# Splitting weights for fp32r products: GpSimd's share of the low parts goes to VectorE

## What was changed

POOL makes no low parts any more. DVE makes the low parts of all pieces, in the order of the list, and they are counted on one semaphore. What POOL did before the tail stays.

```diff
-POOL_LO = [w for w in range(TAIL_W, len(W_ITEMS)) if w % 3 == 0]
-LO_NUMBER = {}
-for _w in range(len(W_ITEMS)):
-    LO_NUMBER[_w] = (_w in POOL_LO, sum((v in POOL_LO) == (_w in POOL_LO) for v in range(_w + 1)))
...
         def lo_wait(eng, w):
 
-            on_pool, n = LO_NUMBER[w]
-            eng.wait_ge(S["pool_lo"] if on_pool else S["piece_lo"], n)
+            eng.wait_ge(S["piece_lo"], w + 1)
...
-                def pool_split(w):
-                    pool.wait_ge(S["piece_hi"], w + 1)
-                    raw, _ = raw_piece(POSITION[W_ITEMS[w]])
-                    nc.gpsimd.tensor_tensor(slot_lo[w_slot(w)], raw, slot_hi[w_slot(w)].bitcast(F32), ALU.subtract
-                                            ).then_inc(S["pool_lo"], 1)
...
-                for w in POOL_LO:
-                    pool_split(w)
-
...
                     w = W_INDEX[ITEMS[p]]
-                    if w in POOL_LO:
-                        return
                     dve.wait_ge(S["piece_hi"], w + 1)
```

More of the change, by code:

```diff
@@ L434, in build @@
             var_summed var_ready std_ready r_small r_spread r_ready t_ready h_hi_ready h_lo_ready ada_summed row_copied row_folded row_mod flw_ready
-            flw_split flw_low open_hi_ready open_used start_lo k1_saved piece_hi piece_used piece_lo pool_lo gate_added gate_summed gate_read
+            flw_split flw_low open_hi_ready open_used start_lo k1_saved piece_hi piece_used piece_lo gate_added gate_summed gate_read
             flog_done q_ready fg_step cum_cleared k_hi_ready k_ready vt_ready v_turned v_hi_ready
```

## The program it belongs to

```python
ada = c @ w_ada + b_ada;  shift, scale, gate = split(ada, 3)
h = layer_norm(x) * (1 + scale) + shift
proj = h @ w_in         # q, k, v of both attentions, forget and output gates, m_fox, m_swa
y_fox = (o_fox * silu(g_fox)) @ w_br_fox
y_swa = (o_swa * silu(g_swa)) @ w_br_swa
merged = sigmoid(m_fox) * y_fox + sigmoid(m_swa) * y_swa
sub = merged @ w_out
x = layer_norm(2 ** 0.25 * x + gate * sub) * ln_g + ln_b
```

## The kernel as it stood

| what | value |
|---|---|
| three runs of the kernel | 920.47, 922.06, 923.85 us, median 922.06 |
| the profiled execution | 922.18 us |
| its span on the slowest core (core 1) | 920.6 us |
| spans of the 8 cores | 910.7 to 920.6 us |
| PE busy on core 1 | 845.5 us, 92% |
| DVE busy | 552.6 us, 60% |
| ACT busy | 428.2 us, 47% |
| POOL busy | 72.5 us, 8% |

### Its profile

One profiled execution on the slowest core, in us unless ns is written; L12 is line 12 of the kernel. 1 busy time (PEld: TensorE's weight loads), 2 busy tenths in 40 slices (PEclk: granted clock), 3 DMA queues, 4 the chain that ended last, 5 costly groups with the idle time before them and its releaser, 6 DMA issues.

```text
span 920.6 us, 14254 instructions; the slowest of 8 cores (910.7 to 920.6 us)
## 1 busy us (share of the span) xinstructions
PE 845.5 (92%) x4332; PEld 652.7 (71%) x4332; DVE 552.6 (60%) x803; ACT 428.2 (47%) x722; POOL 72.5 (8%) x71
## 2 busy tenths in 40 slices
PE   3889999988999999999999899999999999898883
PEld 1366666666778887777787687878787888686662
DVE  3546665356553346676566556765665453688996
ACT  2522322243553345545445445555545553567761
POOL 1000000000000000000000000000000000355651
PEclk9989999989999999999999999999999999999997
DMA  7999976325445346776666476857576456999971
GB/s 219 334 332 334 305 239 207 117 94 180 138 137 162 106 156 191 234 204 206 194 219 217 154 213 215 244 181 229 181 238 203 150 162 218 323 318 317 338 243 46
DMA packets 52202, 195.58 MB, mean 212 GB/s; under 512 B 6160, under 2 KB 8856, under 8 KB 49824
## 3 DMA queue, kind: packets, MB, share of 16 engines
q1 hardware_dynamic: 44096, 181.52, 62.5%
q10 hardware_dynamic: 8032, 13.15, 4.3%
HBM read 188.88 MB, written 5.77 MB: 211 GB/s over the span
## 4 chain that ended last, share of the span: by engine, by line
PE 70%; DVE 10%; DMA 9%; issue 5%; ACT 4%; SPq 1%; DVEq 0%; ACTq 0%
PE units L1283 31%; PE own_bank L1272 6%; PE own_bank L1274 5%; PE own_bank L1273 5%; DMA w_raw<-w_main 5%; DVE w_lo L915 3%; PE turn_bank L1297 3%; DMA x_raw<-x_turned 3%; PE units L1272 2%; PE units L1274 2%; PE units L1273 2%; ACT w_hi L629 2%; DMA ada_ring<-w_ada_tiles 1%; PE score_banks L1267 1%; PE own_bank L1283 1%
## 5 line engine op out<-in xcount | busy, mean ns | idle before, releaser
L915 DVE TENSOR_TENSOR w_lo<-w_raw,w_hi 128x512 fp32r<-128x512 f32 x333 | 223.3, 695 | 186.6 <-ACT w_hi L629 185.5
L629 ACT CAST w_hi<-w_raw 128x512 fp32r<-128x512 f32 x335 | 199.0, 621 | 212.1 <-PE units L1283 101.0
L1283 PE MATMUL units<-h_hi,w_hi 128*128 128x512 f32 x480 | 157.2, 409 | 4.7 <-DVE w_lo L915 2.7
L1283 PE MATMUL units<-h_lo,w_hi 128*128 128x512 f32 x480 | 152.5, 399 | 0.0
L1283 PE MATMUL units<-h_hi,w_lo 128*128 128x512 f32 x480 | 152.1, 398 | 0.0
L1272 PE MATMUL own_bank<-w_hi,h_hi 128*128 128x512 f32 (+1 forms) x288 | 115.9, 402 | 19.0 <-DVE w_lo L915 17.6
L1273 PE MATMUL own_bank<-w_lo,h_hi 128*128 128x512 f32 (+1 forms) x288 | 111.4, 387 | 0.0
L1274 PE MATMUL own_bank<-w_hi,h_lo 128*128 128x512 f32 (+1 forms) x288 | 111.3, 387 | 0.0
L1283 PEld LDWEIGHTS units<-h_lo,w_hi 128*128 128x128 f32 x480 | 91.4, 190 | 22.3
L1283 PEld LDWEIGHTS units<-h_hi,w_lo 128*128 128x128 f32 x480 | 91.0, 190 | 22.3
L1283 PEld LDWEIGHTS units<-h_hi,w_hi 128*128 128x128 f32 x480 | 87.6, 191 | 23.9 <-issue 6.2
(11 more groups left out here) (279 smaller groups left out, 1202.7 us busy)
## 6 DMA issues: line engine op xcount, KB each, us to landing
w_raw<-w_main SPq DMA_DIRECT2D x208, 512.0 KB, 4.6
late_f<-w_main SPq DMA_DIRECT2D x50, 512.0 KB, 14.1
ada_ring<-w_ada_tiles SPq DMA_DIRECT2D x11, 2048.0 KB, 16.9
ada_more<-w_ada_tiles SPq DMA_DIRECT2D x5, 2048.0 KB, 17.5
x_raw<-x_turned SPq DMA_DIRECT2D x8, 1024.0 KB, 17.5
staged<-staging ACTq DMA_DIRECT2D x18, 256.0 KB, 2.4
w_raw<-w_start SPq DMA_DIRECT2D x8, 384.0 KB, 19.1
late_f<-staged ACTq DMA_DIRECT2D x12, 256.0 KB, 14.0
```

The source lines that it names most:

```text
L629: nc.scalar.copy(slot_hi[w_slot(w)], raw).then_inc(S["piece_hi"], 1)
L915: tt(slot_lo[w_slot(w)], raw, slot_hi[w_slot(w)].bitcast(F32), ALU.subtract).then_inc(S["piece_lo"], 1)
L1283: last = mm(banks[a], w, h[:, k, halves[a]], start=(k == 0 and part == 0), stop=(stop and part == 2))
```

## On the chip

Faster: a run takes 0.67% less time than it did.

The changed kernel takes 915.33 us, the kernel before, timed beside it, 921.56 us. The ratio is 0.9933 with a 95% interval of 0.9916 to 0.9951, which on 922.06 us is 6.2 us less (4.5 to 7.7). That is faster, and beyond the 0.3% that can be told from no change. The forecast was 4.7 us less. In some executions the cores of one die (0 to 3 or 4 to 7), or of both, have a lower granted clock and take some per cent longer, whatever the kernel; all comparisons here are between the other executions.

What follows compares the result with a forecast made beforehand. In w_out's product DVE and the saturated weight stream were taken to bound the kernel, with PE waiting. Between DVE's time (3.2 us) and the chain (6.1), 4.7 was taken: 922.1 - 4.7 = 917.4 us, range 914.0 to 921.0.

Steps and rivals of the forecast that it cites:

- POOL's reads hold DVE up: Tail: a DVE operation with both inputs in SBUF stands still until POOL's split ends; 1.78 us instead of 0.68.
- First way, DVE's time: Product with w_out, 850 to 888.9 us: DVE needs 29.6 us instead of 32.8, a gain of 3.2 us.
- Second way, the chain: End of w_out's product: following loads, splits and z_out in DVE's order, PE ends at 900.3 against 906.45, 6.1 us less.
- The choice between the two: Tail: a value between 3.2 and 6.1 us, nearer the middle, was taken as the gain: 4.7 us.
- PE stall ... near 1 us or gone: Before piece (out,2,7) in w_out's product: PE's stall of 3.4 us shrinks to near 1 us or vanishes.
- ACT waiting for DMA later than 881: w_out's product: ACT's waits for weight loads occur later than 881 us; the last one cited before was at 881.26.
- DVE still over nine tenths busy from 850 to 880: w_out's product: DVE stays over nine tenths busy, with 0.60 us from split to split.
- Core 1 remains the slowest: Whole kernel: the other cores gain as much or more, so core 1 should still end last.
- Down to the weight stream: Rival, tail: the last load is the bound, PE ends at 898.4, 8.0 us less, 914.1 us; chance 0.17.
- No gain: Rival, tail: splits queue in DVE or stand alone at about 0.67 us; gain 0 to 2 us, 920 to 922; chance 0.15.
- the sum by 691 ns a split: 850 to 888.9 us: at the skill's 691 ns, 47 splits take 32.5 us and the stretch gains nothing.
- Slower, the help was real: Rival, 850 to 888.9 us: 15 added splits cost their full 0.60 us, 9.0 us, giving 931 us; chance 0.08.

Runs made afterwards that it cites:

- Run 6: Changed kernel with low parts of w_out's 64 pieces made for only the first 128 of 512 columns; ratio to the kernel before 0.9903 (0.9877 to 0.9929).
- run 5: The changed kernel itself, unaltered, timed and profiled again; ratio to the kernel before 0.9920 (0.9900 to 0.9941).
- run 3: Kernel before with POOL's share cut to w_out's product, 21 splits instead of 42; ratio to the kernel before 0.9997 (0.9968 to 1.0026).

## Afterwards

### Why the prediction came out as it did

- **POOL's reads hold DVE up: right.** It was read from rows 5 and 6 alone; runs 1 and 2 show it by putting reads back whose result nobody uses, and writes in their place. The Trainium skill (SBUF — State Buffer, "Who interferes with whom") has this as a rule: a VectorE instruction with two SBUF inputs contends with a GpSimd instruction that reads SBUF, and not with one that only writes it. The runs agree on both halves: 844 ns against 685 for the same group, and a pitch of 0.60 us beside memsets.
- **First way, DVE's time: right.** From 850 to 888.9 the forecast was 28.2 us for 47 splits; they take 28.33. DVE's busy time was to fall by 3.2 us and fell by 3.1. From 829.5 to 850 it was 14.4 us for 24 splits; 25 take 14.59.
- **Second way, the chain: right in its places and in its distances.** The split of (out,2,7) was to run from 880.4 to 881.1 and starts at 880.61; that of (out,3,7) was to end at 893.8 and ends at 894.4; the last matmul was to end at 900.3 and ends at 901.16. From the landing of the load with (out,3,6) to the end of z_out(2) with its gap the forecast was 889.2 to 893.1, 3.9 us; it is 3.9 on each of the eight cores. 6.1 us was forecast for the whole, 5.3 is in the profile, and 6.2 in the timing. That the clock times agree as well is in part luck: the forecast took the tail to start as before, and on this core it started 1.5 us earlier, but the loads did not come earlier with it (that of (out,3,6) landed at 889.82, and at 889.85 in the kernel before).
- **The choice between the two: the step that was off.** "I take a value between 3.2 and 6.1, nearer the middle: 4.7 us." The reason was a doubt that DVE would be through by 877.2, since the first way wins it only 2 to 3 us where it needs 4. The trace shows DVE idle for 0.67 us before the split at 877.55, waiting for ACT's cast, and z_out(1) starts 1.5 us after the load of (out,2,6) landed on seven of the eight cores, where 1.4 was forecast: DVE was through in time. The 4 us were counted from 881.45, a time that itself held the stretch of the splits ahead. DVE's busy time and DVE's place in the chain are two things, and where the loads bind it is the place that sets the end. Run 6 says it most plainly: 15 us less of DVE's time brought about 1.5 us at the end. The value taken, 4.7, is nearer to the measured 6.2 than the first way's 3.2, and farther from it than the second way's 6.1.
- **"PE stall ... near 1 us or gone": wrong.** It is 1.98 us before (out,2,7) and 1.76 before (out,3,7). The chain's own numbers would have said so: (out,2,6), split by 877.9, is done on PE at about 879, and (out,2,7) was to start at 881.35. PE keeps only one to two pieces behind DVE, so that most of z_out's 2.5 us shows. In the profile of run 5 the first of the two is 0.77 us and the second 1.99. It cost the forecast nothing, since the sum had it in.
- **"ACT waiting for DMA later than 881": right, though the timeline hardly shows it.** The last such wait that it prints is at 881.01. But from (out,3,0) on, the first cast of each pair starts 0.13 us after the landing of its load, up to the last one at 894.89. The 1.62 us of idle time before the cast at 887.46 are printed as a wait for PE; the load landed at 887.32, so the load was what came last.
- **"DVE still over nine tenths busy from 850 to 880": missed by little.** It is busy for 26.83 of the 30 us. No split is over 0.7 us, as forecast.
- **Core 1 remains the slowest: right, by little,** 914.9 against 914.5 us on core 0. That the others gain as much or more was wrong: core 1's span fell by 5.7 us, and only cores 2 and 7 gained more (7.0 and 6.7); the other five gained 0.5 to 5.6.
- **Rivals.** *Down to the weight stream* (914.1) came in part: ACT follows the loads to the last one, but z_out(2) stands in between on DVE, as was held against it. PE ends 6.3 us after the last load landed on core 1, where the rival had 2.9 (895.5 to 898.4). With the short splits of run 6 it is 5.4 as the median of the cores, beside 6.3 and 5.9 in the changed kernel. *No gain* went by 0.67 us a split; splits came in groups of three to five at 0.60 instead. With it falls the sum by 691 ns a split: that figure is right for one record, 0.68 us here, and not for the distance between two, 0.60. *Slower, the help was real* fell with the result itself and with run 3: POOL's 21 splits in w_out's product are the loss. The Trainium skill was named for this rival with half of what its section says: the same section (Perfetto Trace Analysis, "Optimizing Scalar/DVE Operations") adds that GpSimd and DVE share an SBUF read port, so that handing work from one to the other might not help. The runs bear out that half.

### What to carry to other kernels

Handing a third of an engine's work to a neighbour can be worth nothing when the two take turns at what they read: look for records of one engine that are long exactly while the other runs, and add up the excess before counting the help. Such a loss need not show wherever it arises; here half of the handed-over work cost nothing that the runs can tell, and the other half, in w_out's product, carried the whole loss. A chain that a profile prints can pass through a wait that was none: check which piece each row is. And when two sums of one change differ, ask which of them follows the path that sets the end: the busy time saved is not the time gained.

### What the runs showed of the hardware

- A DVE subtraction with both inputs in SBUF (128x512, fp32) has a record of 0.68 us and a pitch of 0.60; beside one POOL operation that reads SBUF it grew to up to 1.79 us in the kernel before and ended about 0.55 us after POOL's. With one input in PSUM, or beside POOL's memsets, it did not grow.
- Over the same four groups of splits POOL's stretch of DVE was smaller with throwaway subtractions (0.5 us each, POOL records of 1.36 us) than with real ones (0.67 us each, 1.5 us). What besides the shorter records makes the difference was not tried.
- In the changed kernel the last loads of core 1 land 1.22 to 1.28 us apart, from 887.32 to 894.89, while the DMA share falls to 0.39 from 890 to 892 and to 0.15 from 892 to 894. In the kernel before, the last five land at nearly the same times, the last at 894.94. ACT takes each of these loads 0.13 us after it lands, so the order and the rate of the loads in the last 40 us would be the place to look next. That was not tried.
